# Eight phases in the convolution mixer with its layer norm in channel layout, and a buffer for every trailing sum in the gating mixer

## The chip, the cores and the metric

The kernel runs on the 8 NeuronCores of one Trainium2 chip. Each core computes one of the eight prompts (2048 tokens) and 64 of the 512 sample tokens, with the same instructions and without talking to the others. The metric is the device time of the slowest core in microseconds (us); lower is better.

## The reference

The trunk has four layers of width 1024. Layers 0 and 2 hold a pooling and gating mixer, layers 1 and 3 a convolution mixer, and a squared-ReLU feed-forward block (FFN) of width 4096 follows each of them.

```
# even layers                                   # odd layers
h = rmsnorm(x, g);  z = h @ w_in                h = rmsnorm(x, g);  z = h @ w_pw1
a, u, v = z[:512], gelu(z[512:])                glu = z[:1024] * sigmoid(z[1024:])
v = layernorm(v)                                c = depthwise_conv(glu, width 31, causal)
pool = trailing means of a over 2/4/8/16        c = silu(layernorm(c))       # over the 1024 channels
       (one window per 128 channels) - a        x = x + c @ w_pw2
pool = (pool @ w_grp) * scale
gate = u * (causal 128x128 mixing of v + b)     # every layer
x = x + [pool, gate] @ w_out                    x = x + square(relu(rmsnorm(x) @ w1)) @ w2
```

The kernel also returns the last rows of a, of glu and of v as states.

## The kernel before

The instructions of each engine are written out by hand in program order (PE is TensorE, ACT is ScalarE, DVE is VectorE, POOL is GpSimd, SP issues transfers); semaphores tie them together. Channels lie on the 128 partitions in 8 chunks, tokens in the free dimension, in tiles of 512 tokens (0 to 3) and one sample tile of 64 (tile 4). `X` is the fp32 residual, `A` a bf16 buffer of the same shape, `ring` holds four weight pages and is lent out in the mixers. PSUM has 8 banks of 128x512 fp32; `pe_take` hands them out in rotation and waits until the reader of the previous holder is done. Weights come over POOL's queue, other transfers over SP's.

The convolution mixer has three stages. **First**, `pe_c` projects tile after tile in the order `MIXT`; a tile's norm is computed by DVE (`dve_apply`) while the tile ahead is projected. ACT takes the sigmoid and DVE multiplies into `stage`, tokens grouped by their number modulo 4; for that the normed tile is read with a stride of four (`qs`). SP's `shuffle_in` then turns `stage` into `gluP`: a block has 32 channels times 4 phases on the partitions, 32 blocks in all. **Second**, for each block DVE's `build` makes the 9 weight matrices from `wP` (the row L1270), PE runs 9 matmuls of 512 columns (L787), 9 narrow ones for the sample (L790) and 2 that add a block's values and squares for the layer norm (L768, L770); ACT copies the block out twice (L989, L993). **Third**, DVE subtracts the mean and multiplies by the root in four quarters of 128 columns, ACT's Silu writes 32 pieces of 128 columns per quarter (L1011), SP's `shuffle_out` brings each quarter back to channels with 16 transfers, and PE multiplies by `pw2`; DVE adds into `X` with a stride of four (L1320).

In the gating mixer PE runs, for each tile T, the v columns, the pooling products of tile T-1 (`pe_ab_mix`, L687), the a columns, the output product of tile T-1, the u columns and the gate products. POOL forms the trailing sums of the four groups (L556) into `fbufs`, three buffers taken in turn over all sums: group 3 of a tile has to wait until DVE has read group 0 of the same tile (L1179). DVE reads them after the u columns, and then runs the gate (L1158, L1163).

## Time and profile before

| | |
|---|---|
| median of 3 runs | 3163.62 us (3162.3 to 3594.27) |
| profiled execution | 3164.6 us |
| its span, slowest core | 3163.5 us (cores 3148.7 to 3163.5) |
| busy in the span | PE 2725.5 us, DVE 1533.7, ACT 878.4, POOL 156.8 |

The profiled execution lasted 1.1 us longer than its span, and is 1 us from the median. PE is busy 86% of the span; what stands against that is the idle time, and the rows further down say where it lies. PEclk is the clock that TensorE was granted, as a share of full speed.

### The profile page before, as it was taken

Reading aid. Unit: us, or ns where it says so; the run is one execution under the profiler, and the core shown is the slowest. Engines: PE = TensorE matmul, PEld = TensorE weight load, DVE = VectorE, ACT = ScalarE, POOL = GpSimd, SP = SyncE. Lnnn points to the kernel's source line nnn. Section 1 sums busy time; section 2 is a strip of 40 time slices with the busy share of each in tenths; the row PEclk is TensorE's granted clock in tenths of the full one; section 3 lists DMA queues with packets and bytes.
Section 4 is the critical chain, followed back from the end, with each engine's and each line's share of the span. In section 5 each row is a group of like instructions: output and inputs, shape, how many; then the busy total and the mean of one; then the engine's idle time right before and its main releaser. Section 6 shows DMA issues by size and latency. Waiting matters only on the chain.

```text
span 3163.5 us, 41160 instructions; the slowest of 8 cores (3148.7 to 3163.5 us)
## 1 busy us (share of the span) xinstructions
PE 2725.5 (86%) x15343; PEld 1273.5 (40%) x15343; DVE 1533.7 (48%) x2257; ACT 878.4 (28%) x1398; POOL 156.8 (5%) x172
## 2 busy tenths in 40 slices
PE   4989999997793389999998899999887545999997
PEld 1434444443341134444443444444433212444443
DVE  4656433354365544434565644335344653544346
ACT  3333112113146221111234311112232651311122
POOL 2220000000000000000022100000000000000000
PEclk9989999998896699999999999999998877999998
DMA  9015311310401611132030522311113027021103
GB/s 193 26 39 80 54 27 28 54 15 12 79 1 40 103 31 27 27 54 37 6 54 1 92 34 47 54 27 28 18 32 56 14 38 111 1 54 27 27 1 110
DMA packets 163185, 139.18 MB, mean 44 GB/s; under 512 B 89424, under 2 KB 112336, under 8 KB 162896
## 3 DMA queue, kind: packets, MB, share of 16 engines
q0 software_dynamic: 59296, 93.50, 18.9%
q1 hardware_dynamic: 103696, 43.06, 6.2%
q8 instruction: 127, 2.08, 0.3%
q14 instruction: 66, 0.54, 0.1%
HBM read 202.70 MB, written 14.15 MB: 69 GB/s over the span
## 4 chain that ended last, share of the span: by engine, by line
PE 76%; DVE 8%; SPq 4%; ACT 4%; issue 3%; DMA 3%; POOL 1%; DVEq 0%; ACTq 0%; POOLq 0%
PE psum L598 70%; PE psum L787 4%; SPq L426 4%; ACT work L1011 2%; DVE work L1076 1%; DVE A L1065 1%; DMA work<-wsTs 1%; DMA ncp<-work 1%; POOL work L556 1%; DVE A L1076 1%; DVE work L1158 1%; DVE A L1163 1%; SPq L410 1%; DMA A<-work 1%; PE psum L768 0%
## 5 line engine op out<-in xcount | busy, mean ns | idle before, releaser
L598 PE MATMUL psum<-A,ring 128*128 128x512 bf16 (+1 forms) x6400 | 1182.3, 347 | 22.8 <-DVE A L1076 16.1
L598 PE MATMUL psum<-work,ring 128*128 128x512 bf16 (+1 forms) x6400 | 1168.6, 345 | 21.6 <-DVE work L1076 20.7
L598 PEld LDWEIGHTS psum<-A,ring 128*128 128x128 bf16 x6400 | 544.9, 99 | 642.2 <-issue 55.0
L598 PEld LDWEIGHTS psum<-work,ring 128*128 128x128 bf16 x6400 | 542.9, 99 | 633.7 <-issue 35.2
L866 ACT ACTIVATE work<-psum 128x512 f32<-128x512 f32 x528 | 315.2, 597 | 1554.9 <-PE psum L598 1549.4
L1112 DVE TENSOR_TENSOR work<-psum,work 128x512 bf16<-128x512 f32 x528 | 362.8, 691 | 578.8 <-ACT work L866 578.8
L1088 DVE TENSOR_TENSOR X<-psum,X 128x512 f32<-128x512 f32 x594 | 408.2, 690 | 413.5 <-PE psum L598 413.5
L598 PE MATMUL psum<-A,work 128*128 128x512 bf16 (+1 forms) x640 | 130.4, 370 | 121.0 <-DMA A<-work 121.0
L787 PE MATMUL psum<-A,work 128*128 128x512 bf16 x576 | 137.9, 386 | 37.9 <-DVE work L1270 37.8
L1076 DVE SCALAR_TENSOR_TENSOR A<-X,pcols_sb,n_rt 128x512 bf16<-128x512 f32 x192 | 138.0, 743 | 17.1 <-ACT n_rt L851 17.1
L598 PEld LDWEIGHTS psum<-A,work 128*128 128x128 bf16 x640 | 57.6, 104 | 193.0 <-issue 141.4
L594 PE MATMUL psum<-A,ones_b 128*128 128x512 bf16 (+1 forms) x35 | 13.2, 383 | 141.3 <-DVE A L1065 141.3
L838 ACT ACTIVATE A<-X 128x2048 bf16<-128x2048 f32 (+1 forms) x63 | 109.2, 1760 | 44.4 <-DMA X<-xT 33.2
L1258 DVE TENSOR_TENSOR ring<-psum,work 128x512 bf16<-128x512 f32 x64 | 44.0, 691 | 152.7 <-PE psum L598 108.2
L1320 DVE TENSOR_TENSOR X<-psum,X 128x512 f32<-128x512 f32 x64 | 66.8, 1079 | 88.9 <-PE psum L598 88.9
L1011 ACT ACTIVATE work<-ring,pcols_sb 128x128 bf16<-128x128 f32 x256 | 99.4, 480 | 25.9 <-DVE ring L1305 25.9
L1270 DVE TENSOR_TENSOR work<-blk_sb,work 128x1152 bf16<-128x1152 bf16 x64 | 86.4, 1352 | 31.9 <-DMA ncp<-work 31.9
L439 POOL DMA_DIRECT2D ring<-ffn_w x32 | 28.1, 880 | 1483.7 <-PE psum L598 1054.2
L1065 DVE TENSOR_TENSOR A<-A 128x2048 bf16<-128x2048 bf16 (+5 forms) x105 | 70.2, 670 | 64.7 <-ACT A L838 57.5
L787 PEld LDWEIGHTS psum<-A,work 128*128 128x128 bf16 x576 | 56.1, 98 | 108.5 <-issue 54.0
L598 PE MATMUL psum<-ring,A 128*128 128x512 bf16 (+1 forms) x272 | 65.4, 400 | 19.5 <-DVE A L1076 10.6
L977 ACT ACTIVATE work<-psum 128x512 f32<-128x512 f32 (+1 forms) x80 | 41.0, 521 | 142.7 <-PE psum L598 137.2
(104 smaller groups left out, 1051.8 us busy)
## 6 DMA issues: line engine op xcount, KB each, us to landing
ring<-ffn_w POOLq DMA_DIRECT2D x32, 2048.0 KB, 17.5
ring<-c_w_pw POOLq DMA_DIRECT2D x4, 2048.0 KB, 16.2
A<-work SPq DMA_DIRECT2D x128, 64.0 KB, 2.2
yT<-X SPq DMA_DIRECT2D x8, 1024.0 KB, 4.2
ring<-ab_w_in POOLq DMA_DIRECT2D x6, 1024.0 KB, 13.8
X<-xT SPq DMA_DIRECT2D x3, 2048.0 KB, 26.2
ring<-ab_w_out POOLq DMA_DIRECT2D x2, 2048.0 KB, 33.1
A<-ring SPq DMA_DIRECT2D x32, 128.0 KB, 3.2
```

The source lines that it names most:

```text
L426: SP.e.dma_start(out=Av[32 * ii:32 * ii + 32, :, x0 + w * r:x0 + w * r + w], in_=ov[32 * r:32 * r + 32, :, ii, 0:w]).then_inc(*sig.up(l, 16))
L598: ins = PE.e.matmul(out, lhsT=lhs(k), rhs=rhs(k), start=(k == 0), stop=(k == 7), skip_group_check=True)
L787: PE.e.matmul(psum[:, b, :], lhsT=dg[:, 4 * d:4 * d + 4, :], rhs=gluP[:, blk, 8 - d:520 - d], start=(d == 0), stop=(d == ND - 1))
L838: ACT.e.activation(out=norm_dst(key)[:, lo:hi, :], in_=X[:, lo:hi, t.x0:t.x0 + t.n], func=AF.Square).then_inc(*squared.up(key + (hi,)))
L866: ACT.e.activation(out=rbs[n % 2], in_=psum[:, banks.of["h", l, q, ti, j], :], func=AF.Relu).then_inc(*relued.up((l, q, ti, j)))
L1011: ACT.e.activation(out=o[:, blk, :], in_=cv(l, blk, blk + 1, 128 * t, 128 * t + 128)[:, 0, :], func=AF.Silu, scale=pc(PC_LNG + i * NB + bl ...
L1065: DVE.e.tensor_tensor(out=sq[:, 0:w, :], in0=sq[:, 0:w, :], in1=sq[:, w:2 * w, :], op=ALU.add).then_inc(*added.up(key + (w,) if w > 1 else ...
L1076: DVE.e.scalar_tensor_tensor(out=out, in0=x, scalar=pc(norm_gain(key) + c), in1=r, op0=ALU.mult, op1=ALU.mult).then_inc(*normed.up(key + ( ...
L1088: DVE.e.tensor_tensor(out=x, in0=ps, in1=x, op=ALU.add).then_inc(*xnew.up(key))
L1112: DVE.e.tensor_tensor(out=hb[:, j, :] if ti < 4 else hb[:, :, :NS], in0=psum[:, banks.of["h", l, q, ti, j], :] if ti < 4 else smp(psum[:, ...
L1270: DVE.e.tensor_tensor(out=dgs[blk % 3], in0=blk32[:].unsqueeze(1).to_broadcast([128, 4 * ND, 32]), in1=wP[:, blk, :].unsqueeze(2).to_broad ...
L1320: DVE.e.tensor_tensor(out=xo, in0=ph(psum[:, banks.of["p", l, ti, o], :t.n]), in1=xo, op=ALU.add).then_inc(*xnew.up(("p", l, ti, o)))
```

## The change

The convolution mixer groups tokens modulo 8: a block has 16 channels times 8 phases, and there are 64 blocks of 256 columns with 5 matrices each (the phases that reach back 31 tokens). The glu is written in phase order from a strided PSUM read, so tiles are normed in token order; the norms of tiles 0 and 1 are computed in the FFN ahead, and the sample tile moves to third place and into two PSUM banks. `shuffle_in` waits for each channel chunk of the last tile and moves 16 channels at a time, five transfers on SP's queue and three on POOL's per chunk. ACT copies a conv block once, into one of five small buffers (`evs`), and SP moves it from there into `Dv`, which holds the conv output by channels; the first five copies wait for the state output `ncp`, as they share its bytes. The layer norm then runs by 512-token tiles on channels: sums come from matmuls with a constant 1/1024, Silu writes 512 columns into `A` in token order, and `shuffle_out` is gone. Tiles 0 and 1 are summed during the convolution, tiles 2 and 3 during the output product of tile 0. In the gating mixer each trailing sum has its own buffer, and the pooling products stand after the second a group. The first FFN weight of each quarter is loaded in two halves.

```
-NB = 32
-ND = 9
-GC = 8 + SEQ // 4
...
+ND = 5
+HALO = 4
+GC = HALO + SEQ // 8
+NEV = 5
...
-    fbufs = [ring[:, 2, 4608 + 1054 * j:5662 + 1054 * j].bitcast(F32) for j in range(3)]
...
+    fbufs = [ring[:, 2, 4608 + 1054 * j:5662 + 1054 * j].bitcast(F32) for j in range(3)] + [pbufs[1]]
...
+    evs = [wview(30720 + 1024 * j, [256], F32) for j in range(NEV)]
...
+    dgs = [wview(37888 + 1280 * j, [ND, 128], BF16) for j in range(2)]
...
+    stage = ring[:, 2:4, :].rearrange("p a (c q s) -> p (a c) q s", q=8, s=SEQ // 8)
+    Dv = ring[:].rearrange("p a n -> p (a n)").bitcast(F32).rearrange("p (c q s) -> p c q s", q=8, s=SEQ // 8)
...
-    MIXT = [0, 4, 1, 2, 3]
...
+    MIXT = [0, 1, 4, 2, 3]
...
-        SP.wait_ge(*glu.at((l, 1, 7)))
...
-        shuffle_in(0, 0, 0, 8)
-        SP.wait_ge(*glu.at((l, 3, 3)))
-        shuffle_in(1, 1, 0, 4)
...
+        for c in range(8):
+            shuffle_in(SP, 0, l, c, 0, NSH)
         SP.wait_ge(*glu.at((l, "new", 7)))
         with nc.allow_non_contiguous_dma(reason="small state rows"):
             SP.e.dma_start(out=ncp[i], in_=gl[:, :, 0:32]).then_inc(*d_gl.up((l, "p"), 16))
-        shuffle_in(2, 1, 4, 8)
...
+        for blk in range(NB):
+            c, ii = blk // 8, blk % 8
+            if blk == 0:
+                SP.wait_ge(*cacc.at((l, 3, 7)))
+            if blk == 32:
+                for cc in range(8):
+                    SP.wait_ge(*d_sh[cc][0].at((l, NSH - 1)))
+                    SP.wait_ge(*d_sh[cc][1].at((l, 7)))
+            SP.wait_ge(*convw.at((l, blk)))
+            SP.e.dma_start(out=Dv[16 * ii:16 * ii + 16, c, :, :], in_=evs[blk % NEV]).then_inc(*d_ev[blk % NEV].up((l, blk), 16))
...
-        for t in range(3):
-            SP.wait_ge(*silued.at((l, t, 31)))
-            shuffle_out(d_so[t], louts[t % 2], 512 * t, 128)
...
-        p = w1_page(l, q)
-        load(p, 0, (l, "w1", q), rview(p, 0, 8, 1024), w1_d[l].rearrange("(kc p) n -> p kc n", p=128)[:, :, q * 1024:(q + 1) * 1024])
...
+        p, wv = w1_page(l, q), w1_d[l].rearrange("(kc p) n -> p kc n", p=128)
+        for j in range(2):
+            load(p, j, (l, "w1", q), rview(p, 0, 8, 1024)[:, :, 512 * j:512 * j + 512],
+                 wv[:, :, q * 1024 + 512 * j:q * 1024 + 512 * j + 512])
...
-                n = 4 * T + g - 3
-                if n >= 0:
-                    POOL.wait_ge(*pooledr.at((l, n // 4, n % 4)))
+                if T:
+                    POOL.wait_ge(*pooledr.at((l, T - 1, g if g < 2 else 3)))
...
-                    fin, bufs = fbufs[(4 * T + g) % 3], pbufs
+                    fin, bufs = fbufs[g], pbufs
...
+    def shuffle_in(eng, j, l, c, i0, i1):
+
+        eng.wait_ge(*glu.at((l, 3, c)))
+        for i in range(i0, i1):
+            eng.e.dma_start(out=gluP[:, 8 * c + i, HALO:GC], in_=stage[16 * i:16 * i + 16, c, :, :]
+                            ).then_inc(*d_sh[c][j].up((l, i), 16))
...
+        load_wP(l, 0)
+        load_wP(l, 1)
+        for c in range(8):
+            shuffle_in(POOL, 1, l, c, NSH, 8)
         POOL.wait_ge(*cacc.at((l, 3, 7)))
-        POOL.wait_ge(*d_shs.at(l))
         POOL.e.dma_start(out=pw2, in_=w_pw2_d[i].rearrange("(kc p) n -> p kc n", p=128)).then_inc(*d_pw2.up(l, 16))
...
+                if mix and c == 2 and T < 4:
+                    pe_ab_mix(l, T - 1)
...
-            if T:
-                pe_ab_mix(l, T - 1)
...
-            four(aacc, "a", acopied, T, w_a)
+            four(aacc, "a", acopied, T, w_a, T > 0)
...
+                    pe_take(("lm", l, t), cnorm, (l, t, 1, "mean"), ps_mean(t))
...
+                PE.wait_ge(*cvcopy.at((l, t, c)))
+                PE.e.matmul(psum[:, ps_mean(t), :], lhsT=mean_b[:], rhs=cvb[t % 2], start=(c == 0), stop=(c == 7),
...
+                PE.wait_ge(*convsq.at((l, t, c)))
+                PE.e.matmul(psum[:, ps_sq(t), :], lhsT=mean_b[:], rhs=sqb[t % 2], start=(c == 0), stop=(c == 7),
...
+            if blk % 8 == 0:
+                PE.wait_ge(*d_sh[c][0].at((l, NSH - 1)))
+                PE.wait_ge(*d_sh[c][1].at((l, 7)))
+            if blk % 2 == 0:
+                b = pe_take(("cv", l, blk // 2), convw, (l, blk + 1), blk // 2 % 3)
...
-            dg = dgs[blk % 3]
+            dg = dgs[blk % 2]
...
+                PE.e.matmul(psum[:, b, 256 * (blk % 2):256 * (blk % 2) + 256], lhsT=dg[:, d, :],
+                            rhs=gluP[:, blk, HALO - d:GC - d], start=(d == 0), stop=(d == ND - 1), skip_group_check=True)
...
-            if blk >= 2:
-                sums(blk - 2)
...
+            if blk % 8 == 5 and c:
+                sums(c - 1, (0, 1))
+        sums(7, (0, 1))
...
+        PE.wait_ge(*d_pw2.at(l))
+        PE.wait_ge(*silued.at((l, 0, 7)))
+        for o in range(8):
+            group(0, o, o % 4)
+            sums(o, (2, 3))
+        PE.wait_ge(*silued.at((l, 1, 7)))
+        for o in range(8):
+            group(1, o, o % 4)
         banks.n = 0
...
+        PE.wait_ge(*silued.at((l, 2, 7)))
+        pe_project(csum, ("p", l, 2), pw2, 2)
+        PE.wait_ge(*silued.at((l, 4, 7)))
+        pe_project(csum, ("p", l, 4), pw2, 4)
+        PE.wait_ge(*silued.at((l, 3, 7)))
+        pe_project(csum, ("p", l, 3), pw2, 3)
         pe_norm(("f", l, 1))
-        proj(2)
...
         for blk in range(NB):
...
-            ACT.wait_ge(*conv.at((l, blk)))
...
-            ACT.e.activation(out=cv(l, blk, blk + 1, 0, 512)[:, 0, :], in_=psum[:, b, :], func=AF.Identity,
-                             bias=pc(PC_BDW + i * NB + blk)).then_inc(*convw.up((l, blk)))
...
+            ACT.wait_ge(*conv.at((l, blk | 1)))
+            if blk >= NEV:
+                ACT.wait_ge(*d_ev[blk % NEV].at((l, blk - NEV)))
+            else:
+                ACT.wait_ge(*d_gl.at((l, "p")))
+                ACT.wait_ge(*d_shs.at(l))
+            ACT.e.activation(out=evs[blk % NEV], in_=psum[:, banks.of["cv", l, blk // 2], 256 * (blk % 2):256 * (blk % 2) + 256],
+                             func=AF.Identity, bias=pc(PC_BDW + i * NB + blk)).then_inc(*convw.up((l, blk)))
+            if blk % 8 == 3 and blk > 8:
+                conv_landed(ACT, l, blk // 8 * 8 - 1)
...
+        def roots(tiles):
+            for t in tiles:
+                ACT.wait_ge(*cstat.at((l, t)))
+                ACT.e.activation(out=rs[t % 2], in_=rs[t % 2], func=AF.Ln, bias=eps_t[:, 0:1]).then_inc(*clog.up((l, t)))
+            for t in tiles:
+                ACT.wait_ge(*clog.at((l, t)))
+                ACT.e.activation(out=rs[t % 2], in_=rs[t % 2], func=AF.Exp, scale=-0.5).then_inc(*croot.up((l, t)))
...
+        def silu(t, c):
+            ACT.wait_ge(*cnorm.at((l, t, c // 4)))
+            ACT.e.activation(out=oct_(Av[:, c, 512 * t:512 * t + 512]), in_=cv(c, t), func=AF.Silu,
+                             scale=pc(PC_CLG + 8 * i + c), bias=pc(PC_CLB + 8 * i + c)).then_inc(*silued.up((l, t, c)))
...
+        mean_square(0)
+        mean_square(1)
+        roots((0, 1))
+        for c in range(8):
+            silu(0, c)
+        for c in range(8):
+            squares(c, (2, 3))
+            silu(1, c)
+        mean_square(2)
+        mean_square(3)
+        ACT.wait_ge(*d_sos.at(l))
+        ACT.e.activation(out=sqb_s, in_=Ds, func=AF.Square).then_inc(*convsq.up((l, "s")))
+        act_squares(("f", l, 0), 0)
+        act_squares(("f", l, 0), 1)
+        roots((2, 3))
+        for c in range(8):
+            silu(2, c)
+        for c in range(8):
+            silu(3, c)
...
+        for c in range(8):
+            ACT.wait_ge(*cnorm.at((l, "s")))
+            ACT.e.activation(out=Av[:, c, SEQ:NTOK].rearrange("p (s q) -> p q s", q=4),
+                             in_=Ds[:, c, :].rearrange("p (q s) -> p q s", q=4), func=AF.Silu,
+                             scale=pc(PC_CLG + 8 * i + c), bias=pc(PC_CLB + 8 * i + c)).then_inc(*silued.up((l, 4, c)))
+        act_squares(("f", l, 1), 0)
+        act_squares(("f", l, 1), 1)
...
-            if blk >= 3:
-                DVE.wait_ge(*conv.at((l, blk - 3)))
-            DVE.e.tensor_tensor(out=dgs[blk % 3], in0=blk32[:].unsqueeze(1).to_broadcast([128, 4 * ND, 32]),
-                                in1=wP[:, blk, :].unsqueeze(2).to_broadcast([128, 4 * ND, 32]), op=ALU.mult
...
+            if blk >= 2:
+                DVE.wait_ge(*conv.at((l, blk - 2)))
...
+            DVE.e.tensor_tensor(out=dgs[blk % 2].rearrange("p d (c r) -> p d c r", r=8),
+                                in0=blk8[:].unsqueeze(1).to_broadcast([128, ND, 16, 8]),
+                                in1=w.unsqueeze(2).to_broadcast([128, ND, 16, 8]), op=ALU.mult).then_inc(*built.up((l, blk)))
...
+            if blk % 8 == 3 and blk > 8:
+                conv_landed(DVE, l, blk // 8 * 8 - 1)
+                copies(blk // 8 - 1, (0, 1))
+        conv_landed(DVE, l, NB - 1)
+        copies(7, (0, 1))
...
+        def four(g, t):
+            return Dv[:, 4 * g:4 * g + 4, :, 64 * t:64 * t + 64]
...
+        def minus_mean(t, g):
+            DVE.e.tensor_tensor(out=four(g, t), in0=four(g, t),
+                                in1=by8(psum[:, ps_mean(t), :]).unsqueeze(1).to_broadcast([128, 4, 8, 64]), op=ALU.subtract
...
+        def times_root(t, g):
+            DVE.wait_ge(*croot.at((l, t)))
...
+        variance(1)
+        minus_mean(0, 0)
+        minus_mean(0, 1)
+        times_root(0, 0)
+        times_root(0, 1)
+        sample_in(1)
+        minus_mean(1, 0)
+        minus_mean(1, 1)
+        times_root(1, 0)
+        times_root(1, 1)
+        for o in range(8):
+            copies(o, (2, 3))
+            add(0, o)
+        variance(2)
+        variance(3)
+        for g in range(2):
+            minus_mean(2, g)
+            add(1, 2 * g)
+            add(1, 2 * g + 1)
+        DVE.wait_ge(*d_sos.at(l))
+        DVE.e.tensor_copy(cvb_s, Ds).then_inc(*cvcopy.up((l, "s")))
+        for g in range(2):
+            times_root(2, g)
+            add(1, 2 * g + 4)
+            add(1, 2 * g + 5)
+        dve_add_chunks(("f", l, 0))
+        for g in range(2):
+            minus_mean(3, g)
+        for g in range(2):
+            times_root(3, g)
...
+        DVE.e.tensor_tensor(out=rs_s, in0=psum[:, b, NS:2 * NS], in1=rs_s, op=ALU.subtract
+                            ).then_inc(*cstat.up((l, "s", "var")))
...
+        for o in range(8):
+            add(2, o)
+            dve_apply(("f", l, 0), o)
```

## Rows read from the trace of the kernel before

**Rows 1.** Windows: stretch, length, busy time of each engine, PEclk, DMA share, GB/s.

```profile
340.00:700.00 360.00, 359.30 (x2074) 169.97 (x2071) 153.44 (x218) 64.28 (x104) 5.25 (x6) 1.00 0.23 36
700.80:844.80 144.00, 122.09 (x649) 56.25 (x645) 58.17 (x91) 48.58 (x65) 2.56 (x3) 0.93 0.22 35
844.80:950.10 105.30, 83.77 (x634) 41.35 (x634) 54.67 (x65) 39.31 (x62) 0.87 (x1) 0.90 0.22 32
950.10:1132.00 181.90, 69.59 (x400) 31.38 (x397) 93.67 (x102) 73.30 (x153) 3.49 (x4) 0.68 0.43 70
```

**Rows 2.** Waits of PE from 700 to 1132 us: total, times, longest.

```profile
PE psum L598 <- DMA A<-work: 61.0, 2, 32.0
PE psum L594 <- DVE A L1065: 48.7, 2, 26.2
PE psum L787 <- DVE work L1270: 21.4, 2, 20.9
```

**Rows 3.** Timeline of layer 0's gating mixer: start, length, idle before in brackets.

```profile
163.19 0.74 DVE L1179 SCALAR_TENSOR_TENSOR A<-ring,work 128x512 bf16<-128x512 f32 x1 [3.71 <-POOL ring L556]
...
166.57 0.38 PE L687 MATMUL psum<-A,ring 128*128 128x512 bf16 x1 [1.35 <-DVE work L1158]
...
170.43 9.55 PE L598 MATMUL psum<-A,ring 128*128 128x512 bf16 x32
...
202.06 3.98 POOL L556 TENSOR_TENSOR work<-work 128x526 f32<-128x526 f32 x3 [18.66 <-DVE A L1179]
...
209.22 0.38 PE L687 MATMUL psum<-A,ring 128*128 128x512 bf16 x1 [4.77 <-DVE work L1158]
```

**Rows 4.** Timeline of PE in layer 1: start, length, idle before in brackets.

```profile
817.02 27.79 PE L598 MATMUL psum<-work,ring 128*128 128x512 bf16 x128 [1.28 <-DVE work L1076]
...
942.74 2.11 PE L787 MATMUL psum<-A,work 128*128 128x512 bf16 x9
...
945.34 2.11 PE L787 MATMUL psum<-A,work 128*128 128x512 bf16 x9
...
984.49 15.60 PE L598 MATMUL psum<-A,work 128*128 128x512 bf16 x64 [31.99 <-DMA A<-work]
```

**Rows 5.** Lines by form: busy us, mean ns of one, idle before.

```profile
L1270 DVE TENSOR_TENSOR work<-blk_sb,work 128x1152 bf16<-128x1152 bf16 x64 | 86.4, 1352 | 31.9 <-DMA ncp<-work 31.9
L1065 DVE TENSOR_TENSOR A<-A 128x1024 bf16<-128x1024 bf16 x28 | 19.4, 692 | 2.9
L1305 DVE TENSOR_TENSOR ring<-ring,work 128x1024 f32<-128x1024 f32 x32 | 39.2, 1225 | 3.7 <-DVE ring L1302 0.5
L838 ACT ACTIVATE A<-X 128x2048 bf16<-128x2048 f32 x56 | 105.0, 1902 | 42.3 <-DMA X<-xT 33.2 <-DVE X L1088 9.0
L1011 ACT ACTIVATE work<-ring,pcols_sb 128x128 bf16<-128x128 f32 x256 | 99.4, 480 | 25.9 <-DVE ring L1305 25.9
L1011 ACT ACT_TABLE_LOAD x4 | 5.1, 1283 | 11.3 <-DVE ring L1305 11.3
L1320 DVE TENSOR_TENSOR X<-psum,X 128x512 f32<-128x512 f32 x64 | 66.8, 1079 | 88.9 <-PE psum L598 88.9
L1088 DVE TENSOR_TENSOR X<-psum,X 128x512 f32<-128x512 f32 x594 | 408.2, 690 | 413.5 <-PE psum L598 413.5
```

**Rows 6.** Landing of SP's L397 transfers: the first at 788 us, then three late ones.

```profile
DMA to landing us min/median/max: 2.5/2.5/2.5
...
L397 SPq DMA_DIRECT2D A<-ring x3: 619/624/625, 796.8 to 798.1; - x3
DMA to landing us min/median/max: 3.7/3.9/3.9
```

**Rows 7.** Issues: count, KB each, us to landing; last, L419's min/median/max.

```profile
ncs_new<-work SPq DMA_DIRECT2D x2, 256.0 KB, 2.1
ncp<-work SPq DMA_DIRECT2D x2, 128.0 KB, 15.8
...
DMA to landing us min/median/max: 13.2/15.8/18.3
```

More of the change, by code:

```diff
@@ L704, in four @@
                     ins.then_inc(*acc.up((l, T, c)))
+            if mix and T == 4:
+                pe_ab_mix(l, 3)
         def proj(ti, key=None):
@@ L837, in act_squares @@
         ACT.wait_ge(*x_ready(key, half))
+        if key[0] == "c" and key[2] < 2:
+            ACT.wait_ge(*d_st.at((key[1] - 1, "s")))
         ACT.e.activation(out=norm_dst(key)[:, lo:hi, :], in_=X[:, lo:hi, t.x0:t.x0 + t.n], func=AF.Square
@@ L1030, in act_c, with squares @@
-        ACT.wait_ge(*csamp.at((l, "out")))
-        ACT.wait_ge(*d_so[2].at(l))
-        ACT.e.activation(out=louts[0][:, :, 0:NSEQ], in_=csv, func=AF.Silu).then_inc(*silued.up((l, "s")))
-        quarter(3)
-        ffn_first(1)
+                ACT.e.activation(out=stg_s, in_=gl.rearrange("p c (s q) -> p c q s", q=4), func=AF.Copy
+                                 ).then_inc(*stgs.up(l))
+        def squares(c, pair):
+            for t in pair:
+                if c or t >= 2:
+                    ACT.wait_ge(*lsum.at((l, t, c - 1) if c else (l, t - 2, 7)))
+                ACT.e.activation(out=by8(sqb[t % 2]), in_=cv(c, t), func=AF.Square).then_inc(*convsq.up((l, t, c)))
@@ new lines, in act_c @@
+        mean_square(2)
[9 more added lines that the diff above has]
+            silu(3, c)
+        ACT.wait_ge(*lsum.at((l, "s")))
+        b = banks.of["ls", l]
+        ACT.e.activation(out=rs_s, in_=psum[:, b, 0:NS], func=AF.Square).then_inc(*meansq.up((l, "s")))
@@ L1323, in ffn_first @@
-        def ffn_first(st):
-            dve_add_chunks(("f", l, st))
-            for c in range(8):
-                dve_apply(("f", l, st), c)
-        def bcast(base):
-            return pcols[:, base + i * NB:base + i * NB + NB].unsqueeze(2).to_broadcast([128, NB, NSEQ])
-        DVE.wait_ge(*lsum.at((l, NB - 1)))
-        stats(0, 0, 128, psum[:, PS1, 0:128], psum[:, PS2, 0:128])
-        quarter(0)
-        DVE.wait_ge(*built.at((l, NB - 1)))
-        DVE.e.tensor_tensor(out=csv, in0=psum[:, PSS, :].rearrange("p (b s) -> p b s", s=NSEQ), in1=bcast(PC_BDW),
-                            op=ALU.add).then_inc(*csamp.up((l, "in")))
@@ L1355, in dve_c, with variance @@
-        quarter(3)
-        ffn_first(1)
-        proj(2)
-        proj(4)
-        proj(3)
+            if blk == 32:
+                sample_in(0)
+            if blk % 8 == 3 and blk > 8:
[3 more added lines that the diff above has]
+        copies(7, (0, 1))
+        def variance(t):
+            DVE.wait_ge(*meansq.at((l, t)))
+            DVE.wait_ge(*lsum.at((l, t, 7)))
+            DVE.e.tensor_tensor(out=rs[t % 2], in0=psum[:, ps_sq(t), :], in1=rs[t % 2], op=ALU.subtract
+                                ).then_inc(*cstat.up((l, t)))
@@ L1361, in write_program @@
+        dve_add_chunks(("f", l, 1))
+        add(4, 7)
+        for o in range(8):
+            add(3, o)
     pe_program()
```

495 lines of the change are left out of this document (216 added, 279 removed).

## The prediction

> **What bounds the kernel now.** I read the windows first, because the kernel has stages with different limits. In the FFN PE works 359.3 of 360 us at full clock: nothing is to be had there. The convolution mixer of layer 1 has three stages, input product (144.0 us), convolution (105.3) and layer norm with output product (181.9), and in them PE idles 21.9, 21.5 and 112.3 us [rows 1]. That is 156 us in a layer, and there are two such layers. Who ends those waits is in the second view: transfers that bring Silu's result back to channels (61.0 us), the norm of the FFN's first tiles, which DVE can only build behind the quarters (48.7), and the first weight matrix, held until a state output has landed (21.4) [rows 2]. The reader is to see there that PE waits for order and latency, and never for bandwidth: a chain DVE, ACT, SP, PE runs four times, once per quarter.
>
> In the gating mixer the pattern is smaller. Group 3's trailing sum waits on POOL for a free buffer until DVE has read group 0 (18.66 us), so DVE stalls 3.71 us on POOL, the gate comes late, and each of a tile's pooling products waits about 1.35 us for a bank that the gate still holds (four in a row: 4.6 us). The 32 matmuls behind it take 9.55 us, where 32 at 0.216 are 6.9 [rows 3]; I put the rest down to the clock, which falls where PE idles (0.68 in the third stage [rows 1]).
>
> **The change part by part.** All sums are for layer 1 and against the profiled 3164.6 us.
>
> *Input product.* A full tile is 128 matmuls in 27.8 us [rows 4]; four make 111.2. The sample tile's 128 narrow ones come to about 4 us. Of the stalls only that before the last tile stays: its norm still has one tile's time, less the root's table load, and cost 1.28 us before [rows 4]. DVE's multiply reads PSUM with a stride of eight; a stride of four in SBUF made an add of 690 ns last 1079 [rows 5], so at worst 0.7 us more per piece, hidden in 3.5 us of PE work. New: 117 us, a gain of 27.
>
> *Convolution, start.* The turning of `stage` now follows chunk by chunk, so the data are there. But the first five evictions wait for `ncp`, and that stands on SP's queue behind five transfers for the last chunk, issued at 0.62 us each [rows 6], some 5 us after the stage's end. It took 13.2 and 18.3 us to land, beside the output weights that POOL loads at that moment, while an output of 256 KB took 2.1 us in a quiet spell [rows 7]. Both meet again. PE can fill three banks, six blocks, and then stands. I put the first eviction at 20 us (14 if `ncp` gets ahead of the weights, 27 if 64 smaller turning transfers leave a backlog).
>
> *Convolution, steady.* Before, a block took 945.34 − 942.74 = 2.60 us [rows 4]: 11 wide matmuls at 0.216 and 9 narrow ones at 0.025. Now it is 5 of half width and 5 narrow, 0.67 us. A matrix build has 640 elements instead of 1152: 0.75 us at the old rate, 0.43 at that of a 16-bit add whose operands are all dense [rows 5]. In the new build all three operands step by one inside, so I take 0.5. With two matrix buffers a block takes between 0.67 (build hidden) and 1.17 (one after the other), and DVE's copies and PE's sums come every eight blocks: 1.0. Then the transfer: each block goes through one of five buffers into 16 partitions, 128 KB. The old turning sent 128 KB to 32 partitions every 0.62 us, and over 16 of them the landing grew from 2.5 to 3.9 us [rows 6]: about 0.7 us of service each. With half the partitions it is between 0.7 and 1.4. Every eight blocks DVE waits for the landing of older blocks before its copies, with the next build queued behind, and ACT before its squares, with the next eviction behind; at a landing of 3 us, four blocks old, that costs little. On POOL the turning transfers stand ahead of the output weights, needed only in the third stage, and of later matrix rows, needed from block 16. I take 1.1 us per block as the larger of the two limits, and put the last matmul at 20 + 64 × 1.1 − 1 = 89 us, where it was at 105. Gain 16.
>
> On the 16 partitions a rule of the Trainium skill speaks against the change: SBUF — State Buffer, "Door 1: The DMA port swizzle", says that a transfer is limited by the ports that its partitions reach, 189 GB/s measured for partitions 0 to 31 and 104 for 0 to 15. By its figures 128 KB take 1.26 us, an estimate. The 0.7 us of the old rows are 187 GB/s, which agrees with the first figure; no row of before has the second case.
>
> *Layer norm and output product*, counted from the last convolution matmul. Two evictions, a landing of 3 us, copies, squares and the last sums: 6 us. Squares and variances of two tiles, then logarithms and exponentials with a table load of 1.28 [rows 5] and steps of 0.7 (an estimate: 480 ns for 128 elements in L1011, 0.83 more for each further one as L838 has it, less their overlap), end at 10.5; DVE meanwhile subtracts and multiplies in pieces of 2048 elements, 2.3 us each (twice the 1225 ns of 1024 [rows 5], less the start), and is through with tile 0 at 16.5. Silu: a piece of 128 costs 99.4/256 = 0.39 us, and 384 more elements at 0.83 ns make 0.71; eight of them behind a table load end at 21.3. There PE starts, before at 34. Then eight groups with their sums, 8 × 2.6 us, after a wait of 4 us for DVE's tile 1: 46. Tile 1's product: 60. Tile 2's product waits 6 us for subtract, multiply, Silu and the FFN norm's sums, and the clock restarts low (15.6 us for 64 matmuls [rows 4]): 82. The sample tile's norm stands on ACT behind tile 3's Silu and two table loads: 5 us of waiting, 2 of work. Tile 3's product: 104. Silu writes with a stride of 16 bytes, the distance that stretched the add above by half; I add 3 us: 107, between 98 and 122. Old: 181.9, so a gain of 75. The adds into X return from 1079 to 690 ns, hidden.
>
> *Second layer.* `ncp` landed 5 us sooner there [rows 7], so its old stages were 5 us shorter and its gain is 5 less.
>
> *Gating mixer.* With its own buffer group 3's sum starts right after group 2's, and DVE's 3.7 us go. The products move behind two a groups, which gives the gate 3.5 us more; what is late next, the a groups' own banks, comes free one gate step earlier than needed. Each of three tiles saves 4.6 us of waiting and 2.7 of low clock; the last tile saves 4 of its 4.77 and what follows it. About 25 us per layer, 50 in all (35 to 55). The halved weight loads lie behind matmuls: nothing.
>
> Sum: 2 × (27 + 16 + 75) − 5 + 50 = 281, and 3164.6 − 281 = 2883. The profiled run is 1 us from the median, so that is the forecast of the median.
>
> **The rivals.** *Few partitions, one after the other.* The five buffers drain at 1.4 us each and the turning transfers leave a backlog: the first eviction at 27, the last matmul at 116 instead of 89, 27 us per layer, and the clock may fall since PE is busy half the time. Time 2937. For it: the growth from 2.5 to 3.9 us [rows 6]. Against it: neighbouring blocks go to different partitions, which may be served beside each other. This is what the rule above would make of it.
>
> *The transfers hide.* Blocks at 0.9 us and `ncp` at 14: 19 us less per layer, 2845. For it: 256 KB in 2.1 us [rows 7]. Against it: the weights still load at that moment.
>
> *The gating half doesn't do what it says, or strided pieces cost half again.* Without the gate's gain 2933; with Silu at 1.1 us and its waits, 15 us per layer, 2913; both 2963.
>
> *Slower.* The buffers' transfers land like `ncp`, in 18 us, throughout and not just beside the weights: five in 19.4 us are 3.9 per block, 248 us of convolution against 70, so 2883 + 2 × 178 = 3239. It decides from a landing of some 14 us on (2.9 per block, 141 us per layer). Only small pieces beside large ones have shown that [rows 7].
>
> **How the numbers follow.** Forecast 0.45, few partitions 0.27, hidden transfers 0.13, the third 0.13, slower 0.02. The range takes the bounds together without their far corners: 2825 to 2965. A measurement tells 2%, 63 us, from no change; 3100 is the edge. Faster by more 0.93, within 0.05, slower 0.02.
>
> **What would show it.** The input product without holes until its last tile; then PE idle between block 6 and the landing of `ncp`; a block period near 1.1 us and, in the waits, whether ACT waits for the buffers' transfers or PE for DVE's build; PE's first output product 21 us after the last convolution matmul; no pooling product waiting for the gate. It would be wrong if the landing of the buffers' transfers grew above 4 us, or if the clock fell through the convolution.

## The result: 3001 us, faster, and 118 us short of the forecast

The changed kernel takes 3001.8 and 3000.1 us where the kernel before takes 3162.3 and 3163.6; the ratio is 0.949, 95% interval [0.945, 0.953]. The gain is 162 us. A gain of 281 us was forecast (from 3164.6 to 2883 us, range 2825 to 2965): the sign was right, the size was not, and the time lies outside the range.

Runs in which a whole die ran at a lower granted clock are left out, and since in some of the others pairs of cores lose 23 to 47 us that way (in dense_silu 0.91 against 0.98 from 1400 to 1800 us), experiments are also compared by the median of the cores. "By the cores" means this median of the eight spans in the profiled run, which is 2994 us for the changed kernel.

I read the profile of the changed kernel in the order of the forecast, on its slowest core (core 1). First the windows of the three stages of layer 1, which answer to the last three of [rows 1] (stretch, length, busy time of PE, PEld, DVE, ACT, POOL, PEclk, DMA share, GB/s):

```profile
673.00:789.50 116.50, 115.08 (x649) 53.94 (x645) 40.68 (x73) 40.62 (x52) 15.96 (x26) 1.00 0.32 44
789.50:900.60 111.10, 67.45 (x669) 50.03 (x668) 36.77 (x81) 34.83 (x76) 5.68 (x10) 0.77 0.67 106
900.60:1040.60 140.00, 78.04 (x375) 33.08 (x376) 77.26 (x89) 112.37 (x88) 5.26 (x6) 0.75 0.26 37
```

The input product went from 144.0 to 116.5 us (forecast 117) and has no holes: PE is busy for 115.08. The convolution did not get shorter but longer, 111.1 against 105.3 (forecast 89); by the median of the cores it is some 107 against 104. Layer norm and output product went from 181.9 to 140.0 (forecast 107). ACT, now the busiest engine of that stage, went from 73 to 112 us in it. What PE waits for in layer 1, against [rows 2] (total, times, longest):

```profile
PE psum L631 <- ACT A L1075: 42.8, 3, 28.4
PE psum L830 <- DVE work L1350: 23.6, 8, 6.1
PE psum L830 <- ACT work L1051: 17.1, 1, 17.1
PE psum L631 <- ACT n_rt L899: 7.2, 1, 7.2
```

The 61.0 us for turning transfers are gone, and of the 48.7 for the FFN's norm one wait of 3.6 is left. In their place stand Silu (L1075), the matrix build (L1350), and one wait for the first eviction (L1051; an eviction is ACT's copy of a block out of PSUM). PE's timeline puts them in place, against [rows 4] (start, length, idle before in brackets):

```profile
761.72 27.79 PE L631 MATMUL psum<-work,ring 128*128 128x512 bf16 x128 [1.42 <-DVE work L1153]
...
812.64 1.23 PE L830 MATMUL psum<-A,work 128*128 128x256 bf16 x5 [17.07 <-ACT work L1051]
...
825.44 1.22 PE L830 MATMUL psum<-A,work 128*128 128x256 bf16 x5 [6.13 <-DVE work L1350]
...
830.47 0.71 PE L830 MATMUL psum<-A,work 128*128 128x256 bf16 x5
...
833.60 0.71 PE L830 MATMUL psum<-A,work 128*128 128x256 bf16 x5
...
837.24 1.22 PE L830 MATMUL psum<-A,work 128*128 128x256 bf16 x5 [2.83 <-DVE work L1350]
...
936.50 3.57 PE L631 MATMUL psum<-A,work 128*128 128x512 bf16 x8 [28.42 <-ACT A L1075]
...
966.37 15.42 PE L631 MATMUL psum<-A,work 128*128 128x512 bf16 x64 [2.27 <-ACT A L1075]
...
998.45 12.98 PE L631 MATMUL psum<-A,work 128*128 128x512 bf16 x48 [12.07 <-ACT A L1075]
...
1018.60 21.93 PE L631 MATMUL psum<-A,work 128*128 128x512 bf16 x144 [7.17 <-ACT n_rt L899]
```

The pauses before the build return once in eight blocks, 11.8 us apart (837.24 − 825.44). Between them the blocks come every 0.78 us (four from 830.47 to 833.60); with the pauses the 58 blocks from 812.6 to 900.6 take 88/58 = 1.52 us each. Who holds DVE there is in DVE's own waits from 789 to 901 us: the copies (L1358) wait for landings (the arrival of an eviction's transfer in `Dv`), and the next build is queued behind them.

```profile
DVE n_rt L1358 <- DMA ring<-work: 19.7, 7, 5.8
```

The costs of single instructions, against [rows 5]:

```profile
L1075 ACT ACTIVATE A<-ring,pcols_sb 128x512 bf16<-128x512 f32 x64 | 153.5, 2745 | 0.1
L1335 DVE TENSOR_TENSOR ring<-psum,work 128x512 bf16<-128x512 f32 x64 | 44.2, 691 | 138.8 <-PE psum L631 118.1 <-ACT work L1027 20.7
L1350 DVE TENSOR_TENSOR work<-blk_sb,work 128x640 bf16<-128x640 bf16 x128 | 61.4, 490 | 98.7 <-PE psum L833 97.9
L1027 ACT ACTIVATE work<-psum 128x512 f32<-128x512 f32 x66 | 39.3, 596 | 139.7 <-PE psum L631 134.9 <-DVE ring L1335 4.7
```

A build takes 490 ns as forecast. DVE and ACT read PSUM with a stride of eight at no price (691 and 596 ns; reads of PSUM side by side take 691 in L1189 and 597 in L919). Silu, one instruction for 512 elements, takes 2745 ns:

```profile
917.70 18.55 ACT L1075 ACTIVATE A<-ring,pcols_sb 128x512 bf16<-128x512 f32 x8
```

These eight in a row follow each other at 2.26 us, where 0.71 was forecast. Last the transfers from 789 to 888 us, against [rows 6, 7] (count, KB each, us to landing), and the first evictions, which wait for `ncp` (start, length, idle before):

```profile
ring<-work SPq DMA_DIRECT2D x54, 128.0 KB, 4.0
work<-c_w_pw POOLq DMA_DIRECT2D x1, 2048.0 KB, 18.3
...
ncp<-work SPq DMA_DIRECT2D x1, 128.0 KB, 17.7
```

```profile
811.54 1.93 ACT L1051 ACTIVATE work<-psum,pcols_sb 128x256 f32<-128x256 f32 x5 [23.01 <-DMA ncp<-work]
```

### The profile page after: what moved, and what is told of

Same layout as the page of the kernel before. It is cut to its first block, busy times and chain, and to the rows that moved or that the text cites. A ratio compares the mean times of both kernels' runs of the same rounds, so it can differ in the third digit from the quotient of the medians.

```text
span 3000.5 us, 41700 instructions; the slowest of 8 cores (2989.6 to 3000.5 us)
## 1 busy us (share of the span) xinstructions
PE 2680.3 (89%) x15375; PEld 1285.2 (43%) x15375; DVE 1467.0 (49%) x2266; ACT 943.3 (31%) x1284; POOL 207.6 (7%) x251
## 4 chain that ended last, share of the span: by engine, by line
PE 80%; DVE 5%; ACT 5%; DMA 5%; issue 3%; SPq 1%; DVEq 0%; POOL 0%; ACTq 0%; POOLq 0%
PE psum L631 77%; ACT A L1075 4%; DMA ring<-work 2%; PE psum L830 1%; DMA ncp<-work 1%; DMA work<-wsTs 1%; DVE A L1144 1%; DVE A L1153 1%; PE psum L812 1%; PE psum L809 1%; ACT work L919 0%; DVE X L1153 0%; DVE X L1165 0%; ACT work L1051 0%; SPq L444 0%
## 5 line engine op out<-in xcount | busy, mean ns | idle before, releaser
L631 PE MATMUL psum<-work,ring 128*128 128x512 bf16 (+1 forms) x6400 | 1156.3, 342 | 2.5 <-DVE work L1153 2.5
L919 ACT ACTIVATE work<-psum 128x512 f32<-128x512 f32 x528 | 315.0, 597 | 1461.5 <-PE psum L631 1452.9
L1165 DVE TENSOR_TENSOR X<-psum,X 128x512 f32<-128x512 f32 x660 | 452.4, 690 | 456.1 <-PE psum L631 455.7
L1189 DVE TENSOR_TENSOR work<-psum,work 128x512 bf16<-128x512 f32 x528 | 362.5, 691 | 576.2 <-ACT work L919 575.9
L631 PE MATMUL psum<-A,work 128*128 128x512 bf16 (+1 forms) x640 | 134.3, 372 | 99.8 <-ACT A L1075 85.4
L830 PE MATMUL psum<-A,work 128*128 128x256 bf16 x640 | 105.8, 307 | 87.0 <-DVE work L1350 47.7
L1075 ACT ACTIVATE A<-ring,pcols_sb 128x512 bf16<-128x512 f32 x64 | 153.5, 2745 | 0.1
L454 POOL DMA_DIRECT2D ring<-ffn_w x48 | 42.2, 885 | 1313.1 <-PE psum L631 1009.8
L1350 DVE TENSOR_TENSOR work<-blk_sb,work 128x640 bf16<-128x640 bf16 x128 | 61.4, 490 | 98.7 <-PE psum L833 97.9
L1051 ACT ACTIVATE work<-psum,pcols_sb 128x256 f32<-128x256 f32 x128 | 55.3, 472 | 142.9 <-PE psum L833 79.0
L1144 DVE TENSOR_TENSOR A<-A 128x2048 bf16<-128x2048 bf16 (+5 forms) x105 | 78.6, 750 | 28.1 <-ACT A L891 20.4
L1027 ACT ACTIVATE work<-psum 128x512 f32<-128x512 f32 x66 | 39.3, 596 | 139.7 <-PE psum L631 134.9
L572 POOL TENSOR_TENSOR work<-work 128x526 f32<-128x526 f32 (+7 forms) x70 | 74.2, 1059 | 14.7 <-ACT work L993 6.4
## 6 DMA issues: line engine op xcount, KB each, us to landing
ring<-ffn_w POOLq DMA_DIRECT2D x32, 1024.0 KB, 16.7
```

The costliest lines, as they stand in the source:

```text
L572: POOL.e.tensor_tensor(out=sl(dst, lo, L), in0=sl(cur, lo, L), in1=sl(cur, lo - sh, L - sh), op=ALU.add).then_inc(*summed.up((l, T, g, ste ...
L631: ins = PE.e.matmul(out, lhsT=lhs(k), rhs=rhs(k), start=(k == 0), stop=(k == 7), skip_group_check=True)
L830: PE.e.matmul(psum[:, b, 256 * (blk % 2):256 * (blk % 2) + 256], lhsT=dg[:, d, :], rhs=gluP[:, blk, HALO - d:GC - d], start=(d == 0), stop ...
L919: ACT.e.activation(out=rbs[n % 2], in_=psum[:, banks.of["h", l, q, ti, j], :], func=AF.Relu).then_inc(*relued.up((l, q, ti, j)))
L1051: ACT.e.activation(out=evs[blk % NEV], in_=psum[:, banks.of["cv", l, blk // 2], 256 * (blk % 2):256 * (blk % 2) + 256], func=AF.Identity, ...
L1075: ACT.e.activation(out=oct_(Av[:, c, 512 * t:512 * t + 512]), in_=cv(c, t), func=AF.Silu, scale=pc(PC_CLG + 8 * i + c), bias=pc(PC_CLB + 8 ...
```

## The experiments

All are edits of the changed kernel unless another is named. The table has, in us, the time (median of the runs, or the single one), the median of the cores, and two stretches from core 1 in layer 1: from the first to the last convolution matmul, and from there to the FFN's first matmul. The convolution of the changed kernel lies between 101 and 109 us on the eight cores (median 106), so a few us in that column say little by themselves. In spaced2, wide32, both_wide32 and best_wide32 elements land in the wrong places, and best_few_weights leaves most of the output weights out: they stand here for their times alone.

| run | time | cores | convolution | to the FFN |
|---|---|---|---|---|
| changed kernel | 3001 | 2994 | 109.5 | 140.1 |
| dense_silu | 2952.8 | 2923 | 106.4 | 103.5 |
| read_strided | 2942.8 | 2937 | 106.1 | 110.0 |
| spaced2 | 2929.3 | 2922 | 104.4 | 105.1 |
| late_copies | 2988.3 | 2960 | 86.4 | 141.9 |
| pw2_late | 2992.5 | 2978 | 89.9 | 147.3 |
| wide32 | 2991.9 | 2981 | 99.8 | 138.5 |
| dense_late | 2890.4 | 2886 | 85.8 | 106.3 |
| both_wide32 | 2916.8 | 2869 | 78.6 | 103.3 |
| best | 2886.0 | 2881 | 84.4 | 104.3 |
| best_wide32 | 2870.5 | 2866 | 80.4 | 102.1 |
| best_few_weights | 2886.9 | 2862 | 74.7 | 104.3 |

**Silu's write.** Three runs change only how Silu walks through its elements (and dense_silu, with it, how the adds read them). dense_silu:

```
-  activation(out=oct_(Av[:, c, tile]), in_=cv(c, t), func=AF.Silu, ...)   # s*8+q: 16 bytes apart
+  activation(out=by8(Av[:, c, tile]), in_=cv(c, t), func=AF.Silu, ...)    # q*64+s: side by side
-  tensor_tensor(out=x, in0=ps, in1=x, op=ALU.add)
+  tensor_tensor(out=x, in0=ps.rearrange("p (q s) -> p s q", q=8), in1=x, op=ALU.add)
```

> Edit to the changed kernel: Silu writes its 512 elements side by side, still ordered by phases, and the add into X reads PSUM with a stride of eight instead. Theory 1 (the write with 16 bytes from one element to the next makes Silu slow): eight Silu in a row take 0.7 to 0.8 us each instead of 2.3; the first output product comes 22 to 24 us after the last convolution matmul instead of 36; the stretch from there to the FFN goes from 140 to 100 to 110 us in each of the two layers, so 60 to 80 us less in all, about 2930. The adds stay at 0.7 us, as the multiply that reads PSUM with a stride of eight does. Theory 2 (Silu of 512 elements is slow by its reading of the ring, or by itself): 2.3 us each as before, time within 10 us of the changed kernel's 3000. Theory 3 (the cost only moves): Silu is short but the adds grow to 1.1 us or more and PE waits for its banks; gain under 30 us.

Its Silu, and PE's first output products (start, length):

```profile
917.60 5.75 ACT L1075 ACTIVATE A<-ring,pcols_sb 128x512 bf16<-128x512 f32 x8
...
923.60 3.16 PE L631 MATMUL psum<-A,work 128*128 128x512 bf16 x8 [15.62 <-ACT A L1075]
...
929.29 1.89 PE L631 MATMUL psum<-A,work 128*128 128x512 bf16 x8
...
931.88 1.89 PE L631 MATMUL psum<-A,work 128*128 128x512 bf16 x8
```

Theory 1 holds with its numbers: 0.71 us from one Silu to the next ((5.75 − 0.80)/7), the first product 23.2 us after the last convolution matmul instead of 36.0, groups with sums at 2.59 us, 103.5 us to the FFN, adds at 689 ns, 71 us less by the cores.

read_strided turns the walk round, so that the write is dense and the read has the spacing:

```
+  activation(out=Av[:, c, tile].rearrange("p (s q) -> p s q", q=8),
+             in_=cv(c, t).rearrange("p q s -> p s q"), func=AF.Silu, ...)
```

> Edit to the changed kernel: Silu walks through its 512 elements in the other order: it reads the ring with 1024 bytes from one element to the next and writes side by side, in the order of X. Theory 1 (only the spaced write of 2-byte elements is slow): 0.7 to 0.8 us each, and a gain like that of the dense write, 60 to 80 us. Theory 2 (any spacing in SBUF costs ScalarE, read or write): about 2.3 us each and no gain.

```profile
916.26 9.44 ACT L1075 ACTIVATE A<-ring,pcols_sb 128x512 bf16<-128x512 f32 x8
```

In between, nearer to theory 1: 1.17 us each and 57 us less by the cores. A read with 1024 bytes from one element to the next is not free, but costs under a third as much extra (0.46 us) as the write with 16 bytes (1.55).

spaced2 writes with 4 bytes from one element to the next:

```
+  activation(out=Av[:, c, tile].rearrange("p (j s h) -> p h j s", h=2, j=4),
+             in_=cv(c, t).rearrange("p (h j) s -> p h j s", h=2), func=AF.Silu, ...)
```

> Edit to the changed kernel: Silu writes its bf16 elements 4 bytes apart instead of 16, so each 16 bytes are met four times in a row in place of once; the elements of a channel land in another order, so the output product works on mixed columns. Theory 1 (the cost comes from touching a new stretch of 16 bytes with each element): 0.7 to 1.1 us each and a gain of 60 to 70 us. Theory 2 (any write of 2 bytes that does not join its neighbour costs the same): 2.3 us as in the changed kernel, no gain.

```profile
920.16 6.57 ACT L1075 ACTIVATE A<-ring,pcols_sb 128x512 bf16<-128x512 f32 x8
```

Theory 1: 0.80 us each, the whole gain (72 us by the cores). So it is neither Silu, nor its read, nor a gap between elements as such; it is the 16 bytes from one written element to the next. Distances between 4 and 16 bytes, and above 16, were not tried.

**The wait for landings.** late_copies moves the copies, squares and sums of a finished chunk to later blocks of the next group:

```
-  if blk % 8 == 3 and blk > 8:    # DVE, ACT: conv_landed(...), copies / squares of chunk blk//8 - 1
+  if blk % 8 == 6 and blk > 8:    # DVE (ACT: == 7)
-  if blk % 8 == 5 and c:          # PE: sums(c - 1)
+  if blk % 8 == 2 and c > 1:      # PE: sums(c - 2); sums(6) after the last block
```

> Edit to the changed kernel: the copies and squares of a channel chunk come three and four blocks later in the group of eight, and their sums five blocks later. Theory 1 (each group loses its time because DVE waits for a landing with the next matrix build queued behind, and the clock drops while PE stands): a group of eight blocks goes from 11.8 us to 8 to 8.5, the convolution from 111 to 85 to 90 us, 40 to 50 us in all, about 2955. Theory 2 (transfers into 16 partitions are served one after the other at 1.3 to 1.4 us): the evictions now wait for their buffers, a group stays at 10.5 to 11.5 us, and the gain is under 10 us.

The convolution of layer 1 got 23 us shorter on core 1 and 20 by the median of the cores (86 for 106), the time 34 by the cores, a little under theory 1: some 2 us per layer come back behind the convolution, where the last sums now come later. What ACT waits for from 790 to 890 us shows why it was not more: the evictions now wait for their buffers, in the changed kernel for 8.3 us in 12 waits, here

```profile
ACT work L1052 <- DMA ring<-work: 24.9, 36, 2.1
```

wide32 asks whether the 16 partitions are to blame:

```
-  dma_start(out=Dv[16*ii:16*ii+16, c, :, :], in_=evs[blk % NEV])
+  dma_start(out=Dv[32*(ii//2):32*(ii//2)+32, c, 4*(ii%2):4*(ii%2)+4, :], in_=evs[blk % NEV])
```

> Edit to the changed kernel: each eviction's 128 KB go to 32 partitions with half of the phases each, in place of 16 partitions with all eight; pieces of 1 KB, their number and the bytes stay. The channels then lie in the wrong places, so the layer norm works on mixed data; nothing else changes. Theory 1 (a transfer into 16 partitions is served at half the rate of one into 32): the landing goes from 3.9 us to 3.2 to 3.4, a group of eight blocks gets 0.5 to 1.5 us shorter because it waits for landings, and the time falls by 5 to 20 us. Theory 2 (the number of partitions does not matter at this size): landing 3.8 to 4.0 us, time within 5 us on the undisturbed cores.

```profile
ring<-work SPq DMA_DIRECT2D x54, 128.0 KB, 3.4
```

Theory 1: 3.4 us instead of 4.0, 13 us less by the cores. The number of partitions counts, as a part of each landing.

**The state output.** pw2_late moves one load on POOL's queue:

```
-  dma_start(out=pw2, ...)                   # after the input product
+  POOL.wait_ge(*built.at((l, 63)))          # after the last matrix build
+  dma_start(out=pw2, ...)
```

> Edit to the changed kernel: the output weights are loaded after the last matrix build instead of right after the input product. Theory 1 (the state output is slow because 2 MB of weights pass at that moment): it lands within 3 to 6 us of its issue instead of 18, the first eviction comes 8 to 10 us after the input product instead of 22, 12 to 14 us per layer, about 25 in all, 2975; the weights, 18 us under way, land before the first output product, which stays 36 us after the last convolution matmul. Theory 2 (its 128-byte pieces are slow by themselves, or wait behind the turning transfers): it still takes 13 us or more, and the gain is under 5 us.

```profile
ncp<-work SPq DMA_DIRECT2D x1, 128.0 KB, 2.9
```

```profile
800.63 0.71 PE L831 MATMUL psum<-A,work 128*128 128x256 bf16 x5 [2.28 <-ACT work L1052]
...
896.94 0.58 PE L810 MATMUL psum<-n_rt,mean_b 128*128 128x512 bf16 x1 [11.76 <-DVE n_rt L1359]
```

The mechanism is theory 1's: 2.9 us instead of 17.7, and PE's 17.07 us become 2.28. But the weights now pass beside the last evictions, whose sums wait 11.76 us where they waited 5.6 (the longest landing of an eviction goes from 6 us to 8.5 or more). By the cores 16 us are left of the 25 expected.

**Both edits together.** dense_late is dense_silu and late_copies in one kernel.

> Both edits to the changed kernel: the dense write of Silu, and the copies, squares and sums later in the group. Theory 1 (these two terms, and only they, make up the distance between the forecast and the result): their gains add up, 65 to 75 us and 35 to 40 us by the cores of the two runs, and the time is 2880 to 2900 against the forecast's 2883. Theory 2 (they share a cause, so that one edit takes part of the other's gain): 2915 or more.

2890.4 us, ratio to the kernel before 0.911 [0.903, 0.919]; by the cores 108 us less than the changed kernel, and the two edits alone give 71 + 34 = 105. Theory 1: they add up. ACT's evictions show what bounds the convolution now (start, length, idle before):

```profile
820.67 0.47 ACT L1052 ACTIVATE work<-psum,pcols_sb 128x256 f32<-128x256 f32 x1 [0.63 <-DMA ring<-work]
821.78 0.47 ACT L1052 ACTIVATE work<-psum,pcols_sb 128x256 f32<-128x256 f32 x1 [0.64 <-DMA ring<-work]
822.88 0.47 ACT L1052 ACTIVATE work<-psum,pcols_sb 128x256 f32<-128x256 f32 x1 [0.63 <-DMA ring<-work]
```

One per 1.1 us, each waiting for its buffer. both_wide32 adds the edit of wide32:

> The kernel with both edits (dense Silu, later copies), and each eviction's 128 KB sent to 32 partitions with half of the phases each instead of 16 with all; pieces of 1 KB, their number and the bytes stay. The channels lie in the wrong places, nothing else changes. With both edits ACT waits 29 of 66 us of the convolution for the buffers' transfers, an eviction every 1.0 to 1.1 us. Theory 1 (16 partitions set that pace, as 32 took the turning transfers at 0.7): these waits fall under 12 us, the pace is that of builds and matmuls, 0.8 per block and 7.2 to 7.6 per group of eight, 5 to 9 us less per layer, 2868 to 2878 by the cores. Theory 2 (the 128 pieces of 1 KB, or their bytes, set it): the waits stay at 25 to 33 us and the time within 5 us.

```profile
ACT work L1052 <- DMA ring<-work: 12.7, 20, 1.7
```

17 us less by the cores; the waits, 31.1 us in dense_late from 790 to 890 us (26.8 to 31.1 over its cores), fall to 12.7 (8.6 to 16.7). Theory 1, though some of the wait stays.

**Removing the stall as well.** best is dense_late with the output weights loaded in four pieces in place of the one load:

```
+  if 3 <= c <= 6:        # behind load_wP(l, c)
+      k = 2 * c - 6
+      dma_start(out=pw2[:, k:k+2, :], in_=w_pw2[:, k:k+2, :])
```

> As the run with both edits, and the output weights loaded in four pieces of 512 KB behind the matrix rows of the fourth to seventh chunk, so that neither the state output nor the last evictions meet 2 MB at once. Theory 1 (the state output waits for the weights alone): the first eviction 8 to 10 us after the input product as with the late load, without the 6 us that the late load cost at the end of the convolution; 25 us less than with both edits alone, 2855 to 2870. Theory 2 (the pieces delay the evictions' transfers over their whole length): landings of the evictions grow above 5 us, PE waits for the five buffers, and at most 10 us are gained.

```profile
ACT work L1055 <- DMA ring<-work: 38.5, 38, 6.6
ACT work L1055 <- DMA ncp<-work: 8.1, 1, 8.1
```

The state output's wait fell from 22.8 to 8.1 us, and the buffers' rose from 31.1 to 38.5. Theory 2: 5 us gained. Its landings grew in part only: the median stays at 4.6 us as in dense_late, while the longest grow from at most 6.8 us to 9.0 or more. It is still the lowest time of a kernel that computes everything, by 0.15%: 2886.0 us in three runs, ratio to the kernel before 0.910 [0.902, 0.918]. Two runs ask what took the rest. best_wide32 has the transfers into 32 partitions:

> The same edit of the evictions' transfers on the kernel that also loads the output weights in four pieces; the channels again lie in the wrong places. There the state output's stall went from 17 to 2 us, and the time hardly moved, since the evictions waited longer for their buffers. Theory 1 (transfers into 16 partitions are the bound that took back the gain): the convolution gets 8 to 15 us shorter per layer, 2850 to 2865. Theory 2 (the weights' bytes have to pass in any case and take their 18 us of the transfer engines wherever they stand): at most 5 us per layer, 2870 or more.

15 us less than best, but only 3 less than both_wide32, which has the stall. By its size that lies between the theories, but in either width removing the stall is worth next to nothing, which speaks for theory 2. best_few_weights keeps 16 partitions and loads a sixteenth of the weights:

> The kernel with both edits and the weights in four pieces, but only 64 of the 1024 columns of each piece are loaded; the other columns of the output weights are left out, so the output product works on old values there. With whole pieces the first eviction came about 15 us earlier than with both edits alone, and the last convolution matmul only 2 to 4 us earlier (81 to 84 us after the first, against 85 to 86). Theory 1 (the weights' bytes stretch the evictions' transfers wherever they stand): without them an eviction comes every 1.0 us from the start, the last convolution matmul at 70 to 75, and the time falls by 18 to 25 us, 2856 to 2863 by the cores. Theory 2 (the evictions' own transfers and the order of the groups hold that stage, and the early start only lengthens the waits): 80 to 84, time within 5 us of 2881.

```profile
ACT work L1055 <- DMA ring<-work: 24.3, 30, 2.3
```

The last convolution matmul at +74.7 us in layer 1 and +71.0 in layer 3, 18 us less by the cores: theory 1. The weights' 2 MB cost some 9 to 11 us per layer also where they pass in pieces beside the evictions; the stall was the bill of a transfer that has to pass.

**The gating half alone,** put into the kernel before:

```
-  fbufs = [... for j in range(3)];  fin = fbufs[(4 * T + g) % 3];  POOL waits on pooledr of n - 3
+  fbufs = [... for j in range(3)] + [pbufs[1]];  fin = fbufs[g];  POOL waits on pooledr(T - 1, ...)
-  pe_ab_mix(l, T - 1) ahead of the a groups      # and ACT's part with it
+  pe_ab_mix(l, T - 1) ahead of a group 2
```

> The kernel before with the gating mixer's part of the change alone: a buffer for each trailing sum, pooling products behind two a groups. Theory 1 (the forecast's term): the tile's period goes from 44.5 to about 36.5 us, 20 to 28 us per layer and 40 to 55 in all, 3110 to 3125. Theory 2 (part of the changed kernel's shorter gating mixer comes from elsewhere, for example from first weights that load in halves): under 30 us.

3118.3 us against 3164.2, ratio 0.983 [0.972, 0.994]: 46 us, theory 1. The interval excludes no change, though not a gain of less than 2%. PE's norm matmuls of tiles in layer 0 of the kernel before (start, length):

```profile
135.34 0.41 PE L594 MATMUL psum<-A,ones_b 128*128 128x512 bf16 x2
...
179.81 0.38 PE L594 MATMUL psum<-A,ones_b 128*128 128x512 bf16 x1
```

The same and the lines of [rows 3] in the changed kernel:

```profile
118.94 0.41 PE L627 MATMUL psum<-A,ones_b 128*128 128x512 bf16 x2
...
151.16 1.03 PE L720 MATMUL psum<-A,ring 128*128 128x512 bf16 x4
...
155.47 0.38 PE L627 MATMUL psum<-A,ones_b 128*128 128x512 bf16 x1
...
158.74 5.03 POOL L572 TENSOR_TENSOR work<-work 128x526 f32<-128x526 f32 x4
```

There are four pooling products in 1.03 us without a wait, POOL's group 3 runs without one, and from one tile's norm to the next it is 36.5 us where it was 44.5.

## Why the prediction was wrong, by its own steps

*What bounds the kernel:* right. Of the waits it named two are gone but for 3.6 us, and the third, for the state output, stands where it was forecast, now ahead of the first eviction.

*Input product:* right, 116.5 us against 117, with the one stall of 1.42 us that was kept in the sum.

*Convolution, start:* right. First eviction 22.0 us after the stage (811.54), forecast 20; `ncp` met the weights and landed in 17.7 us. pw2_late shows that the meeting is the cause.

*Convolution, steady:* the first failed step is the sentence on the wait for landings, that "at a landing of 3 us, four blocks old, that costs little". Blocks come every 0.8 us between the waits, so four of them cover 3.2 us, and eviction, issue and a landing of 4.0 us are longer; DVE then stands up to 5.8 us with the next build behind it. A longer landing was at hand: 3.9 us in [rows 6], though of turning transfers one behind another. PE's pause has a second price: the clock granted over the stage is 0.77, where it was 0.90, and five matmuls that take 0.71 us elsewhere take 1.22 after a pause. One of the prediction's own signs of being wrong, a clock that falls through the convolution, came true with that. It makes 1.52 us a block for the forecast's 1.1, and 111 us for 89. With the waits moved away (dense_late) the granted clock from 790 to 880 us is 0.89, in the changed kernel 0.77, and the stage ends at 1.4 + 85.8 = 87 us.

The pace of 1.1 us was the right number for the transfers. They take the place of the landing waits as the bound, at 1.1 us per 128 KB, inside the forecast's 0.7 to 1.4; no row singled 1.1 out there, so that is luck. Whether the transfers' rate alone sets it, or the ring of five buffers, is not shown: with all five in use a landing took 4.6 us where the shortest took 3.0, so they slow each other, but no run had a sixth buffer. The rule of the Trainium skill (SBUF — State Buffer, "Door 1: The DMA port swizzle") has the right direction, as wide32 and both_wide32 show, and too high a price: 1.1 us are 119 GB/s, between its 104 and 189. The rival built on 1.4 us and a backlog did not happen: its 116 us come near the 111 measured, but for another reason.

*Layer norm and output product:* the second failed step is the term for Silu, 0.71 us with "3 us" added for the spaced write. The write alone costs 1.55 us per instruction, 2.26 instead of 0.71, and Silu is on the path of every tile, at first itself, then as what the later squares, roots and the sample's norm queue behind on ACT: 36 us in the layer. I had sized it by an add of DVE that has the distance of 16 bytes with 4-byte elements and grew by half [rows 5]; another engine, and another element size, were not in that row. Without that cost (dense_silu) the stage takes 103.5 us against the 104 that the working had before the 3 us: its order of steps was right. The rival of strided pieces had the cause and less than half of its price, 15 us. On the same page of the Trainium skill (SBUF — State Buffer), in the same section, stands that SBUF has lines of 16 bytes and that full speed needs two accesses or more to a line. That agrees with 0.80 us at 4 bytes and 2.26 at 16. There the Trainium skill also says "how far you can stride for free depends on dtype: 4 fp32, 8 bf16, 16 int8". If that means that a stride of 8 bf16 is free, this write differs, and the measurement decides: 8 bf16 is the slow case.

*Second layer:* right in the difference. Layer 1 gave 64 us and layer 3 about 60, 4 less for the forecast's 5.

*Gating mixer:* right, 46 us alone against 50.

*Two slips in the working* changed nothing. The 0.83 ns per element are not in the row of L838: its 1902 ns for 2048 elements are 0.93 each with the start, and 0.74 against the 480 ns for 128 of L1011. The 0.71 us for a Silu that came of it was measured all the same in dense_silu. In the rival named *slower*, 2.9 us per block make 64 × (2.9 − 1.1) = 115 us per layer, not 141.

Together: the two failed steps are worth 108 us by the cores, and 3001 − 2883 = 118 were missing. With both mended the kernel takes 2890 us, 7 from the forecast. What stays open is the rest, 7 to 10 us.

## What to carry to other kernels

Price a changed access pattern with a row of the same engine, element size and direction; where there is none, the upper bound is a multiple (here 3.2), not a half. Where an in-order engine waits for something "n steps old", set n steps at the new pace against the whole way of the transfer, its issue and queue included, and put what is queued behind the wait into the sum. And a stall behind a transfer that must pass in any case is worth only what other work can run beside that transfer without waiting for transfers itself.

## What the runs showed of the hardware

- ScalarE, 512 elements from fp32 to bf16 in SBUF: 0.71 us written side by side, 0.80 with 4 bytes from element to element, 2.26 with 16; 1.17 when the read has 1024 bytes of spacing. Reading PSUM with 32 bytes of spacing was free for ScalarE (596 ns, side by side 597) and VectorE (691 ns, side by side 691).
- An output of 128 KB in rows of 128 bytes took 17.7 us beside a load of 2 MB and 2.9 without that load.
- 128 KB in pieces of 1 KB landed in 4.0 us in 16 partitions and in 3.4 in 32; with five buffers, one after another into 16, they came every 1.1 us.
